# Retention and output weights split by ScalarE and VectorE, scores in four banks, sines and table rows moved

### What does this kernel compute?

```python
proj = x @ w_in                       # 512 x 2048 tokens, 6 x 1024 columns: q, k, v, g, xr, gr
y_ret = retention(q, k, v, g)         # 8 heads: rotary q and k, (q k^T * decay) v, group norm, * silu(g)
y_lru = rglru(xr, gr)                 # causal conv, sigmoid gates, linear recurrence, * gelu(gr)
h = layer_norm(ALPHA * x + concat(y_ret, y_lru) @ w_out)
# PEER: q = h @ w_pq; scores against 2 x 128 keys; top 16 of the 256 best pairs for each of 8 heads
act = gelu(einsum('thkd,td->thk', peer_u[expert], h))
y = einsum('thk,thkd->td', gates * act, peer_v[expert])
out = layer_norm(ALPHA * h + y)
```

### What does the change do?

- The parts of U_QK and U_OUT are made by ScalarE (`mix_high_half`, into hi4) and VectorE (`mix_low`, over the raw slot), no longer by GpSimd; a slot is then loaded again when TensorE has used it, not when it has been split.
- The 16 stores of zeros to gate_d are issued by SyncE between weight loads, no longer by ScalarE behind the recurrence.
- The four score matmuls of a head have a bank each (4, 5, and the banks of its own query and key).
- ScalarE's Exp for the recurrence's decay stands behind the first group's copies, its two sines behind the second group's.
- Table rows of the first tokens: 36 by the end of the query slots where it was 32; the first group's choice is one slot later, its softmax runs 1 slot of ScalarE behind its piece where it was 4, and its row numbers are staged at piece 6.

```diff
+QUERY_ROWS = 2 * K + 4
-    if _n in (1, 5, 9, 12, 16, 19):
+    if _n in (1, 5, 8, 12, 16, 19):
 def rows_by(x):
-        return min(2 * K, 3 * (x - 9) // 2)
-    return min(FIRST_ROWS, 2 * K + 8 * (x - Q_HALVES + 1) // 9)
+        return min(QUERY_ROWS, 1 + 5 * (x - 10) // 3)
+    return min(FIRST_ROWS, QUERY_ROWS + 7 * (x - Q_HALVES + 1) // 8)
 def pieces_by(x):
-    first = 0 if x < 7 else min(8, 4 * (x - 6))
+    first = 0 if x < 8 else min(8, 4 * (x - 7))
+        def score_part(i, p):
+            return (bank(4)[:, 0:SEQ], bank(5)[:, 0:SEQ - P], bank(p)[:, 0:SEQ - 2 * P], bank(2 + p)[:, 0:P])[i]
 # SyncE
-            with sp.Fori(1, U_PQ // NW + 1) as r:
+            with sp.Fori(1, U_QK // NW + 1) as r:
                 for s in range(NW):
                     sp.wait_ge(halves_split, 2 * (NW * r + s + 1 - NW))
                     sp.dma_start(wslot[s], w_units[NW * r + s]).then_inc(w_landed[s], 16)
+            sp.wait_ge(zeros_set, 1)
+            with sp.Fori(U_QK // NW + 1, U_PQ // NW + 1) as r:
+                for s in range(NW):
+                    if s % 2:
+                        sp.dma_start(gate_z[...], zeros...).then_inc(zero_done, 16)
+                    sp.wait_ge(halves_done, 2 * (NW * r + s + 1 - NW))
+                    sp.dma_start(wslot[s], w_units[NW * r + s]).then_inc(w_landed[s], 16)
 # ScalarE
-            act.wait_ge(lam_ready, 1)
-            act.activation(lam[2], lam[1], ACT.Exp, scale=-1.0).then_inc(lam_ready, 1)
-            act.wait_ge(trig_ready, 1)
-            act.activation(sinT, sinT, ACT.Sin).then_inc(sin_done, 1)
-            act.activation(cosT, cosT, ACT.Sin).then_inc(sin_done, 1)
             for g in range(4):
                 if g == 1:
                     act.dma_start(decay, decay_c).then_inc(decay_landed, 16)
+                    act.wait_ge(lam_ready, 1)
+                    act.activation(lam[2], lam[1], ACT.Exp, scale=-1.0).then_inc(lam_ready, 1)
+                if g == 2:
+                    act.wait_ge(trig_ready, 1)
+                    act.activation(sinT, sinT, ACT.Sin).then_inc(sin_done, 1)
+                    act.activation(cosT, cosT, ACT.Sin).then_inc(sin_done, 1)
...
             lru(HEADS - 2, 0, False)
+            def mix_high_half(i, j=0):
+                slot = j % 8
+                act.wait_ge(halves_done, H_SPLIT + (i + j - 3 if ... else -1 if i + j == 0 else 0))
+                half = slot % 2
+                if half == 0:
+                    act.wait_ge(w_landed[slot // 2], 2 * (i + j - slot) + 16 * (U_QK // NW + 1))
+                used = HALF // 2 if ... else HALF
+                act.activation(hi4[:, slot % 4, 0:used], wslot[slot // 2][:, half * HALF:half * HALF + used], ACT.Copy
+                               ).then_inc(hi_done, 1)
+            for i in range(4):
+                mix_high_half(0, i)
             lru(HEADS - 1, 1, False)
-            act.wait_ge(zeros_set, 1)
-            for n in range(16):
-                act.dma_start(gate_z[n], zeros...).then_inc(zero_done, 16)
-            with act.Fori(0, HEADS - 1) as h:
-                act.wait_ge(var_ready, h + 1)
-                act.activation(sd, sd, ACT.Sqrt).then_inc(sd_ready, 1)
+            for i in range(4, 8):
+                mix_high_half(0, i)
+            with act.Fori(0, HEADS // 2 - 1) as r:
+                for p in range(2):
+                    for j in range(4):
+                        mix_high_half(8 * r + 8, 4 * p + j)
+                    norm_sd(2 * r + p)
...
-            for x in range(4):
-                stream_high(x)
+            for i in range(MIX + 8, H_STREAM - H_SPLIT + 4):
+                mix_high_half(i - i % 8, i % 8)
...
-                    if x == piece_slot(m, 4) + (4 if m == 0 else 2):
+                    if x == piece_slot(m, 4) + (1 if m == 0 else 2):
                         softmax(m)
 # GpSimd
-            with pool.Fori(1, U_PQ // NW) as r:
+            with pool.Fori(1, U_QK // NW) as r:
                 for s in range(NW):
                     split_unit(r, s)
 # VectorE
+            def mix_low(i, j=0, used=HALF):
+                slot = j % 8
+                half = slot % 2
+                cols = slice(half * HALF, half * HALF + used)
+                dve.wait_ge(hi_done, i + j + 1)
+                dve.tensor_tensor(lo4[:, slot // 2, half, 0:used], wslot[slot // 2][:, cols],
+                                  hi4[:, slot % 4, 0:used].bitcast(F32), ALU.subtract).then_inc(lows_done, 1)
+            for i in range(4):
+                mix_low(0, i)
             lru(HEADS - 1, 1)
...
                 for p in range(2):
                     h = 2 * r + p
-                    mask(h - 1)
+                    mask(h - 1, 1 - p)
                     rotate_q(h, p)
+                    mix_low(8 * r + (0 if p == 0 else 8), 4 if p == 0 else 0)
+                    mix_low(8 * r + (0 if p == 0 else 8), 5 if p == 0 else 1)
                     rotate_k(h, p)
+                    mix_low(8 * r + (0 if p == 0 else 8), 6 if p == 0 else 2)
+                    mix_low(8 * r + (0 if p == 0 else 8), 7 if p == 0 else 3)
                     group_norm(h - 1, 1 - p)
...
             def add_mix(c):
+                for j in range(3):
+                    mix_low(MIX + 8 * c + 8, j, HALF // 2 if c == 3 and j % 2 else HALF)
                 ...
             for k in range(KT):
-                if k % 5 == 0:
-                    stream_low(k // 5)
+                if k == 15:
+                    stream_low(3)
...
+                    if kind == 0 and m == 0:
+                        dve.tensor_copy(st_u, e1)
+                        dve.drain().then_inc(staged_u, 1)
...
-                if x == 9:
+                if x == 7:
                     finish_tok(3)
 # TensorE
             def scores(h, p, first=False):
                 pe.wait_ge(rot_q, h + 1)
                 pe.wait_ge(rot_k, h + 1)
+                if not first:
+                    pe.wait_ge(masked, TT * h)
                 for i in range(TT):
-                    if not (first and i < 2):
-                        pe.wait_ge(masked, TT * h + i - 1)
-                    pe.matmul(bank(4 + i % 2)[:, 0:SEQ - P * i], kT[p][:, P * i:P * i + P],
+                    pe.matmul(score_part(i, p), kT[p][:, P * i:P * i + P],
                               qT[p][:, P * i:SEQ], start=True, stop=True).then_inc(scores_mm, 1)
```

More of the change, by code:

```diff
@@ L41 @@
 H_STREAM = 2 * U_PQ
+H_SPLIT = 2 * U_QK
 Q_HALVES = 2 * KT
+MIX = 2 * (U_OUT - U_QK)
 H_PEER = 2 * U_PEER
@@ L283, in build @@
         halves_split = sem("halves_split")
+        lows_done = sem("lows_done")
         half_seen_free = sem("half_seen_free")
@@ L379, in _ @@
                 sp.dma_start(wslot[s], w_units[s]).then_inc(w_landed[s], 16)
-            with sp.Fori(1, U_PQ // NW + 1) as r:
+            with sp.Fori(1, U_QK // NW + 1) as r:
                 for s in range(NW):
                     sp.wait_ge(halves_split, 2 * (NW * r + s + 1 - NW))
+                    sp.dma_start(wslot[s], w_units[NW * r + s]).then_inc(w_landed[s], 16)
[3 more added lines that the diff above has]
+                    if s % 2:
+                        sp.dma_start(gate_z[bass.ds(2 * r - 2 * (U_QK // NW + 1) + s // 2, 1)].rearrange(
+                            "a p m t -> p (a m) t"), zeros.rearrange("p (a t) -> p a t", a=1).broadcast_to(
+                            [P, 8, 2 * P])).then_inc(zero_done, 16)
+                    sp.wait_ge(halves_done, 2 * (NW * r + s + 1 - NW))
                     sp.dma_start(wslot[s], w_units[NW * r + s]).then_inc(w_landed[s], 16)
@@ L506, in _, with norm_sd @@
             lru(HEADS - 2, 0, False)
-            lru(HEADS - 1, 1, False)
-            act.wait_ge(zeros_set, 1)
-            for n in range(16):
-                act.dma_start(gate_z[n], zeros.rearrange("p (a t) -> p a t", a=1).broadcast_to([P, 8, 2 * P])
-                              ).then_inc(zero_done, 16)
-            with act.Fori(0, HEADS - 1) as h:
+            def mix_high_half(i, j=0):
+                slot = j % 8
+                act.wait_ge(halves_done, H_SPLIT + (i + j - 3 if not isinstance(i, int) or i + j >= 4 else
+                                                    -1 if i + j == 0 else 0))
+                half = slot % 2
+                if half == 0:
+                    act.wait_ge(w_landed[slot // 2], 2 * (i + j - slot) + 16 * (U_QK // NW + 1))
+                used = HALF // 2 if half and isinstance(i, int) and i + j >= H_STREAM - H_SPLIT else HALF
+                act.activation(hi4[:, slot % 4, 0:used], wslot[slot // 2][:, half * HALF:half * HALF + used], ACT.Copy
+                               ).then_inc(hi_done, 1)
+            for i in range(4):
+                mix_high_half(0, i)
+            lru(HEADS - 1, 1, False)
+            for i in range(4, 8):
+                mix_high_half(0, i)
+            def norm_sd(h):
                 act.wait_ge(var_ready, h + 1)
                 act.activation(sd, sd, ACT.Sqrt).then_inc(sd_ready, 1)
```

(98 more changed lines are left out.)

### What does the profiler show before the change?

One profiled execution on the slowest core, in us unless ns is written; L12 is line 12 of the kernel. 1 busy time (PEld: TensorE's weight loads), 2 busy tenths in 40 slices (PEclk: granted clock), 3 DMA queues, 4 the chain that ended last, 5 costly groups with the idle time before them and its releaser, 6 DMA issues.

```text
span 3012.9 us, 34909 instructions
## 1 busy us (share of the span) xinstructions
PE 2876.7 (95%) x12704; PEld 2308.5 (77%) x12704; DVE 2117.4 (70%) x3009; ACT 717.4 (24%) x1016; POOL 1716.2 (57%) x1029
## 2 busy tenths in 40 slices
PE   7999999999899999999999999999998999999996
PEld 6887777778767888888888888888865766676664
DVE  6006754530368788888888888888668987788778
ACT  1003320010122233222223222223232322232221
POOL 5666654546314376888888888888244333333331
PEclk9999999999999999999999999999999999999998
DMA  5222273242249999999999999999999999999995
GB/s 218 85 97 100 92 248 129 74 165 96 70 146 375 359 352 326 350 354 342 331 337 344 356 349 340 346 344 340 368 344 369 400 375 376 381 396 369 386 396 218
DMA packets 199733, 861.70 MB, mean 286 GB/s; under 512 B 56785, under 2 KB 86609, under 8 KB 106705
## 3 DMA queue, kind: packets, MB, share of 16 engines
q0 software_dynamic: 96256, 402.90, 36.5%
q1 hardware_dynamic: 64368, 400.58, 35.0%
q10 hardware_dynamic: 39008, 57.03, 5.2%
HBM read 809.97 MB, written 50.46 MB: 286 GB/s over the span
## 4 chain that ended last, share of the span: by engine, by line
PE 46%; POOL 18%; issue 13%; DVE 10%; DVEq 5%; DMA 4%; ACTq 2%; ACT 1%; POOLq 0%; SPq 0%
POOL gate_d L717 11%; PE psum L1592 4%; PE psum L1365 3%; PE psum L1367 3%; PE psum L1366 3%; POOL ring L697 3%; PE psum L1345 3%; PE psum L1346 3%; PE psum L1347 3%; PE psum L1594 3%; PE psum L1595 3%; PE psum L1596 3%; DMA work<-products,work 2%; DVE vg L1164 2%; PE psum L1550 2%
## 5 line engine op out<-in xcount | busy, mean ns | idle before, releaser
L717 POOL DMA_INDIRECT gate_d<-work x256 | 547.8, 2140 | 79.6 <-issue 77.7
L1557 PE MATMUL psum<-src_high,hi 128*128 128x384 f32 x1536 | 526.1, 343 | 17.0 <-DVE lo L1008 16.9
L1559 PE MATMUL psum<-src_high,lo 128*128 128x384 f32 x1536 | 514.5, 335 | 0.0
L1558 PE MATMUL psum<-src_low,hi 128*128 128x384 f32 x1536 | 514.4, 335 | 0.0
L545 ACT ACTIVATE hi<-ring 128x1024 fp32r<-128x1024 f32 x230 | 229.8, 1024 | 832.3 <-PE psum L1559 506.6
L697 POOL DMA_INDIRECT ring<-peer_v,work x128 | 177.1, 1383 | 316.3 <-DVE vg L1164 240.9
L1594 PE MATMUL psum<-hi,ab_high 128*128 128x512 f32 x768 | 319.4, 416 | 38.9 <-DVE lo L1273 29.2
L1550 PE MATMUL psum<-big,ring 128*128 128x384 f32 x1024 | 335.4, 486 | 0.0
L684 POOL TENSOR_TENSOR w_low<-ring,w_high 128x1024 fp32r<-128x1024 f32 x128 | 316.1, 2470 | 18.8 <-issue 0.2
L682 POOL TENSOR_SCALAR w_high<-ring 128x1024 fp32r<-128x1024 f32 x128 | 138.0, 1078 | 324.6 <-PE psum L1347 170.3
L1008 DVE TENSOR_TENSOR lo<-ring,hi 128x1024 fp32r<-128x1024 f32 x230 | 272.9, 1189 | 53.9 <-ACT hi L545 40.4
(11 more groups left out here) (265 smaller groups left out, 5316.5 us busy)
## 6 DMA issues: line engine op xcount, KB each, us to landing
ring<-u_units SPq DMA_DIRECT2D x128, 1024.0 KB, 7.0
ring<-peer_v SPq DMA_DIRECT2D x86, 1024.0 KB, 9.2
ring<-w_units SPq DMA_DIRECT2D x79, 1024.0 KB, 4.8
work<-peer_v SPq DMA_DIRECT2D x21, 1024.0 KB, 9.4
big<-peer_v SPq DMA_DIRECT2D x21, 1024.0 KB, 9.5
gate_d<-big ACTq DMA_DIRECT2D x16, 1024.0 KB, 14.2
products<-mid ACTq DMA_DIRECT2D x32, 512.0 KB
big<-gate_d SPq DMA_DIRECT2D x24, 512.0 KB, 9.3
```

The source lines that it names most:

```text
L717: pool.indirect_dma_start(gate_d, bass.IndirectOffsetOnAxis(st_s[side][:, j:j + 1], 0), val_s[side][:, j:j + 1], None, compute_op=ALU.add) ...
L1557: pe.matmul(dst, wh, src_high[:, kt, P:SEQ], start=(kt == 0), stop=False)
L1558: pe.matmul(dst, wh, src_low[:, kt, P:SEQ], start=False, stop=False)
L1559: mm = pe.matmul(dst, wl, src_high[:, kt, P:SEQ], start=False, stop=False)
```

### What were the times without the change?

| | before |
|---|---|
| time, median of 3 runs (lowest, highest) | 3012.17 us (3008.55, 3015.23) |
| the profiled execution's own time | 3014.72 us |
| its span | 3012.9 us |
| granted TensorE clock, mean | 0.984 |
| busy: TensorE (matmul), VectorE, GpSimd, ScalarE | 95%, 70%, 57%, 24% |
| retention heads begin on TensorE | 389 us |
| DMA engines' mean busy share, 1100 to 2080 us | 0.97 |

### Faster or slower?

| | before | after |
|---|---|---|
| time, median (lowest, highest) | 3013.07 us (3008.55, 3015.23), 4 runs | 2978.53 us (2975.38, 2980.41), 4 runs |
| the profiled execution's own time, its span | 3014.72, 3012.9 us | 2980.41, 2978.6 us |
| mean granted TensorE clock | 0.984 | 0.987 |

A forecast was written before the change was run, and what follows sets the result against it. The prediction took TensorE, busy 95% of the span, as the bound, so its waits before the expert stage counted. It summed 11 + 14 + 6 + 2.5 + 4 - 8.5 = 29 us to 2983 us, range 2966 to 3002.

The forecast's parts named there:

- The sines ahead of the first copies: Before the recurrence: the second projection group's 9.2 us wait for ScalarE's sines goes, about 11 us back with the clock.
- The mask: Retention heads: score matmuls' 15.4 us wait mostly goes by moving zero stores to SyncE and using four banks, about 14 us.
- The first softmax: Query stage: TensorE's 4.3 us wait goes as the softmax runs three ScalarE slots earlier after its piece, about 6 us.
- Three splits out of VectorE's path behind the first layer norm: Behind the first layer norm: three splits leave VectorE's path, saving about 2.5 us.
- Four table rows moved ahead of the expert stage: Expert stage: of 16.9 us waited behind late low halves, four rows moved ahead may save 4 us.
- The added wait at the start of the retention heads and before the last head: Retention heads: about 5 us wait plus 1.5 us of clock at the start, about 2 us before the last head's norm.
- The way to the other side: Query stage: VectorE becomes the pace, each late half stalls TensorE about 1 us; costs some 40 us, ending at 3023 us.

### Why the prediction came out nearly right, and which steps of it failed

The main cause of the measured 34.5 us: three waits of TensorE ahead of the expert stage are gone or far shorter, and the half clock behind them went with them. These are the wait for the first copies, held up by the sines on ScalarE; the waits for the decay masks, all but the last head's; and the wait in the expert query stage, held up by the first softmax. In the trace the stages gain 9.8 us up to the recurrence (sines), 14.6 us from there to the output projection (masks, net of what the split costs) and 9.4 us in the query stage (the softmax, which costs 8.2 us there when it alone is put back). That is 33.6 us where the experts begin, and the 1980 us behind pass it on (34.3 us between the two spans). The split of the weights by ScalarE and VectorE, the largest piece of the diff, shows no gain in the total: with it put back on GpSimd the experts begin 1.1 us later and the kernel takes 2977.98 us, against 2978.53.

The prediction was 29 us less, 2983 us. Its steps:

- The sines ahead of the first copies, 11 us: the mechanism held, and the term was about 1 us too large. Moved alone in the kernel before, they took the wait from 9.2 to 2.0 us and brought the recurrence 10.2 us forward.
- The mask, 14 us by two remedies (zero stores off ScalarE's queue for the longest wait, four score banks for the rest): the term was too small, and its division did not hold. The zero stores moved alone shortened the retention stage by 10.2 us, the four banks alone by 12.5 us, both by 16.6 us. Four banks hide the late mask even with the stores left where they were: VectorE then stands 18.7 us for the square root and TensorE 3.1 us (7.0 us with two banks), since TensorE does the next unit between the scores and the matmuls that need the mask.
- The first softmax, 6 us: the mechanism held, and the term was somewhat too small. Put back to four slots behind its piece, with the piece itself a slot later than before, it cost the query stage 8.2 us: a wait of 4.5 us and the slow clock behind.
- Three splits out of VectorE's path behind the first layer norm, 2.5 us: about right. The stretch from the output projection to the experts is 3.2 us longer with the split on GpSimd.
- Four table rows moved ahead of the expert stage, 4 us: not borne out. The expert stage took 1157.9 us before and 1158.3 after, its wait for late low halves rose from 16.9 to 19.5 us, and with the old row pace put back alone the stage took 1153.6 us and the kernel 2980.49 us. As that stage took 1153.6 to 1163.7 us over eight profiles, a saving of 4 us is not excluded either. The step's weakness was in its reason: a wait that has twelve to fifteen occurrences over 1150 us was taken for the price of rows without any row that tied the two together.
- The added wait at the start of the retention heads and before the last head, 8.5 us: this step failed by its size. At the start VectorE makes the first low half behind a recurrence block, and the prediction took the end of that block from the trace before, 4 us behind TensorE's arrival, for a wait of 5 us and 1.5 us of low clock. But the very move that adds the wait stops GpSimd's splits beside that block: its last product takes 0.69 us for 2.49, its scan 1.23 us for 1.94, and with the split put back the block again ends 3.9 us behind TensorE's arrival. TensorE waited 1.8 us, and the clock stayed at 1.00. The 2 us for the last head were about right: its outputs wait 6.4 us, against 3.9 us with the split on GpSimd. Against that kernel, the retention stage's end lies only 2.1 us later, as VectorE is faster in between.
- The way to the other side, VectorE as the pace of the query stage: it did not happen. TensorE stood 0.5 us in all for low halves in that stage, with VectorE busy 98.1 of 118 us in its last stretch.

These two steps went opposite ways (4 us too hopeful as far as is known, 6.4 us too dark), and the other terms are off by 1 to 3 us each, mostly too small. That the total lies only 4.5 us from the forecast is so in part luck. Taken alone the parts do not add up exactly, as the softmax and the three splits both bear on the query stage.

What stays open: the zero stores moved alone bring the experts forward by 9.9 us, but the kernel's median fell by only 3.5 us (interval from 6.9 faster to 2.4 slower). The expert stage took 1153.6 to 1163.7 us over eight profiles, and none of the parts orders those lengths. Smaller edits in the query stage, among them the choice a slot later, its row numbers staged sooner and the last token block of the layer norm finished two slots sooner, were not put back one by one.

### What carries over to other kernels?

Price a wait with what follows it: a stall of 4.5 us made its stage 8.2 us longer here, with the clock at half speed behind it. Before you charge a moved operation with a wait, ask what else the move speeds up at that very place; here the engine that lost the work had been slowing the one that got it. And where two edits cure one wait, count it once: here 10.2 and 12.5 us alone were 16.6 us together.

### What did the runs show of the hardware?

- VectorE operations with both inputs in SBUF were stretched by GpSimd's splits, those with one input in PSUM were not. The rotation's sum takes 691 to 693 ns without the splits and up to 2398 ns with them (median 2067); the products beside it that read PSUM take 683 to 692 ns in the mean either way. The Trainium skill (SBUF — State Buffer, "Who interferes with whom") says that a VectorE instruction with two SBUF inputs contends with a GpSimd instruction that reads SBUF. The trace agrees for this sum, and also for the scan of the recurrence, 1.94 us against 1.23. The Trainium skill (SBUF — State Buffer, "SBUF: two separate sides") says that of the two the one that starts first has the shared ports for the whole instruction and the other blocks. The trace agrees as far as it goes: the sum's excess, at most 1.7 us, is below the 2.4 us of one GpSimd subtraction.
- The granted clock fell to its lower level (0.50 to 0.54 in the window, 1.2 of 2.4 GHz) behind waits of 4.5, 6.4 and 7.0 us, and stayed at 1.00 through the one of 1.8 us. The length of a wait did not settle it alone: behind the same wait of 3.6 us for the mask, the clock averaged 0.88 over 430 to 440 us in the kernel before and 1.00 with the zero stores moved.
- One core's DMA moved 419 GB/s over 4 us in the query stage of the kernel after.

```profile
856.00:860.00 4.00, 4.00 (x13) 2.29 (x13) 4.00 (x4) 0.00 (x0) 1.22 (x1) 1.00 1.00 419
```
